# Taking the gather steps' products right behind the projection's piece of each tick, on TensorE

## The chip, the cores and the metric

The kernel runs on one core of a Trainium2 chip. The metric is the time of one execution on the device in microseconds. The kernel before takes 2178.06 us, the median of 3 runs (2177.06 to 2178.52).

## The reference

One step of a hybrid decoder layer over 512 prompt tokens and 32 sample tokens (8 sequences of 4), in float32. Cut to what matters here:

```
z = rms_norm(x) @ w_in                  # q, k, v, conv GLU, branch gates
A = conv branch (depthwise, width 31, LayerNorm, swish, projection)
B = dilated attention, 3 groups x 8 heads x 64, projected
x1 = x + (sig(gA) * A + sig(gB) * B) @ w_out
h  = rms_norm(x1)
# PEER: 8 heads, product keys, 16 experts per head and token
q = h @ w_peer_q;  s = q . sub_keys;  idx, g = top 16 of (top 16 + top 16)
a[t, k] = h[t] . expert_u[idx[t, k]]
y = x1 + sum_k g[t, k] * gelu(a[t, k]) * expert_v[idx[t, k]]
```

Each token picks 8 x 16 experts of 16384. A row of `expert_uv` holds an expert's u and v side by side (2048 floats, 8 KB).

## The kernel before, in words

The tokens are five tiles: prompt tiles 0 to 3 of 128 rows, and the 32 sample rows. They go through the layer in two phases: first tiles 0, 1 and the sample tile, then tiles 2 and 3. The PEER part is cut into 544 **gather steps** (`ST`). A step has 128 (token, expert) pairs, and five engines in turn work on it:

- POOL starts an indirect DMA (L1113) that fetches 128 rows of `expert_uv`, 1 MB, into one of `RING` = 6 slots of `ring`. It may do so when the product of the step six before has freed the slot (`v_used`).
- DVE multiplies the u halves by the tokens' rows and sums them: `dots` (L1961).
- ACT makes `by_pick` (L1519), takes the GELU (`gel`, L1523), and makes `fold` (L1526), a 128 x 32 matrix that carries each row's weight to its token.
- TensorE multiplies `fold` by the v halves into `acc` (L1353), four matmuls of 256 columns that the profile shows as eight records. This is the **step's product**; it sends `v_used`.

The steps of tiles 0, 1 and the sample tile run beside phase 2, which computes the projections, convolution and attention of tiles 2 and 3. The last 272 steps run alone, behind it.

What every engine does when is written out in advance. `plan()` makes a list of **ticks** (`TICKS`), 508 of them, 267 in phase 1. A tick holds one piece of a projection, `mm` (two k-slices of 512 or 384 columns, `multiply`, L1181), and the small tasks that are due then, sorted by `RANK`. Every engine walks the same list and does its own share. On TensorE the tasks named below are XT, Q, T, H, MT, HT, QT (transposes into the bank `t`; T turns attention scores, L1407, H turns head outputs, L1420, MT, HT and QT are L1448, L1464 and L1474), S (attention scores, L1206), O (weighted sums, L1216), P (spreads a head's picks, L1315), W and C (shifts, L1289 and L1293, and products of the convolution, L1304), L1 and L2 (sums for the LayerNorm, L1430), SC (key scores, L1483).

`MARK[n]` is the number of steps whose products TensorE has taken by the end of tick n. It grows by 0 to 4 a tick in phase 2, mostly by 1. DVE and ACT go ahead of it: at the end of tick n they have done their share of steps up to `MARK[n]` + 2 (`LEAD_V`, `LEAD_A`; `lead()`). POOL has started gathers up to `MARK[n - 1]` + 6 when it begins tick n, and then does the small powers of the tick (L1078, L1079), which wait for DVE. On TensorE, `steps_upto(MARK[n])` stands at the end of the tick: the piece, then the tasks, then the products.

Of the kernel before, what the change touches and what calls it, by code (L numbers as in the profile page):

```python
# [184 lines left out]
def fin_before(t, b):  # L185

    of = [f for f, (_, u, c) in enumerate(FIN) if c == b and STEP_TILES.index(u) < STEP_TILES.index(t)]
    return of[-1] if of else None
# [14 lines left out]
LEAD_V, LEAD_A = 2, 2  # L203
# [215 lines left out]
def step_marks():  # L419

    cost = np.array([sum(map(pe_cost, tick)) + 0.1 for tick in TICKS])
    marks = [0] * len(TICKS)
    early = np.cumsum(cost[START + 7:ENDS[0]])
    for n in range(START + 7, ENDS[0]):
        marks[n] = min(16, int(early[n - START - 7] / 3.2))
    lo, hi = marks[ENDS[0] - 1], BASE[2] - LAG
    rest = np.cumsum(cost[ENDS[0]:])
    for n in range(ENDS[0], len(TICKS)):  # L430
        marks[n] = lo + int((hi - lo) * rest[n - ENDS[0]] / rest[-1] + 1e-9)
    return marks


MARK = step_marks()
# [172 lines left out]
def lead(n, by):  # L608

    return MARK[n] + by if MARK[n] else 0  # L610
# [5 lines left out]
def program(nc, a, sc):  # L616
    with ExitStack() as ctx:
# [100 lines left out]
        def conv_out(k):  # L718
            return feat("y", NT) if k == NT else yT[:, :, :]

        def squares(k):
            return feat("sq", NT) if k == NT else kvr[:, 2 * D:4 * D].rearrange("p (c t) -> p c t", c=DC)
# [13 lines left out]
        def gates(t, q):  # L736
            return gtd[:, q, :] if t == NT else gate_slot(t, q)
# [4 lines left out]
        def turned_q(t):  # L742
            return qpTd if t == NT else hoT[:, t % 2, :, :]
# [42 lines left out]
        def own_rows(j):  # L786

            return ident[:, SUB * j:SUB * (j + 1)]
# [36 lines left out]
        def _(eng):  # L825
# [30 lines left out]
            def load_scores(q):  # L856
                _, t, h = ITEMS[q]
                m, n = tile_rows(t), heads_at_once(t)
                if q:
                    eng.wait_ge(half_done, q)  # L860
                for j in range(h // 2, (h + n + 1) // 2):
                    i = sco_at[t, j]
                    eng.wait_ge(sco_out[i % 2], 16 * (i // 2 + 1))
                for k in range(n):
                    eng.dma_start(sco2[m * k:m * (k + 1), :], sc["sc"][t][0:m, 2 * KEYS * (h + k):2 * KEYS * (h + k + 1)]).then_inc(sco_in, 16)
# [31 lines left out]
            def store(f):  # L897
                _, t, b = FIN[f]
                eng.wait_ge(y_ready, f + 1)
                n = 1 if t == NT else 2  # L900
                rows = bank_rows(ys if t == NT else a["y_p"][0], t, b)
                for c in range(QUAD):
                    eng.dma_start(rows[:, :, 256 * c:256 * (c + 1)], xg[SUB * c:SUB * (c + 1), f % 2, 0:n, :]).then_inc(y_out[f % 2], 16)
# [240 lines left out]
        def _(eng):  # L1144
# [163 lines left out]
            def spread(q):  # L1308

                bank_free(eng, OB, [o_free, o_free], ("P", q))  # L1310
                eng.wait_ge(ig_ready, q + 1)
                for r in range(QUAD):
                    by = igm[:, :, :, PER_HEAD * r:PER_HEAD * (r + 1)].rearrange("p j w s -> p (j w) s")
                    to = ob[SUB * r:SUB * (r + 1), 0:2 * PER_HEAD * QUAD].rearrange("p (x s) -> p x s", s=PER_HEAD)
                    mm = eng.matmul(to, cst[:, C_FOLD:C_FOLD + SUB], by, start=True, stop=True)  # L1315
                mm.then_inc(o_ready, 1)

            def copy_rows(n, t, j):

                if n:  # L1320
                    eng.wait_ge(rep_ready, n)
                else:
                    eng.wait_ge(h2_ready, NTH["N1", 3] + 1)
                    for u in USES[-2:]:
                        freed(eng, ZB, z_free, u)
                for q in range(2):
                    for c in range(QUAD):
                        mm = eng.matmul(zb[q][SUB * c:SUB * (c + 1), :], own_rows(j), h2s[:, t % 2, 512 * q:512 * (q + 1)], start=True, stop=True)
                mm.then_inc(rep_made, 1)
# [3 lines left out]
            def steps_upto(last):  # L1333
                for i in range(done[0], last):
                    if i in TAIL_PICKS:
                        spread(TAIL_PICKS[i])
                    for made in MADE.get(i, ()):
                        copy_rows(*made)
                    t, h, j, s = ST[i]
                    b, col = j // 2, 256 * (j % 2)  # L1340
                    if h == 0 and s == 0 and J_ORDER[t].index(j) % 2 == 0:
                        f = fin_before(t, b)
                        if f is not None:
                            eng.wait_ge(y_ready, f + 1)
                        eng.matmul(acc[b][:, :], zeros, cst[:, 0:512], start=True, stop=False)
                        if t in PAIRS[1]:
                            eng.wait_ge(h2_ready, NTH["N1", t] + 1)
                            for k in (2 * b, 2 * b + 1):
                                for c in range(QUAD):
                                    eng.matmul(acc[b][SUB * c:SUB * (c + 1), 256 * (k % 2):256 * (k % 2) + 256], own_rows(k), x1s[:, t % 2, 256 * c:256 * (c + 1)], start=False, stop=False)  # L1350
                    eng.wait_ge(fold_ready, i + 1)
                    for c in range(QUAD):
                        mm = eng.matmul(acc[b][SUB * c:SUB * (c + 1), col:col + 256], fold[:, i % 4, :], ring[:, i % RING, D + 256 * c:D + 256 * (c + 1)],  # L1353
                                        start=False, stop=(i == FIN[FIN_NO[t, b]][0]))
                    mm.then_inc(v_used, 1)
                done[0] = max(done[0], last)

            eng.wait_ge(c_in, 32)
            for n, tick in enumerate(TICKS):
                if n == ENDS["glu", 0, 3]:  # L1360
                    eng.wait_ge(rest_in, 16)
                for v in tick:
                    if v[0] == "mm":
                        multiply(*v[1:])
                    elif v[0] == "XT":
# [5 lines left out]
                        for j in range(4):  # L1371
                            mm = eng.transpose(tpb[:, P * j:P * j + m], rows[:, 512 * q + P * j:512 * q + P * (j + 1)], cst[0:m, C_ID:C_ID + m])
                        mm.then_inc(tp_ready, 1)
                    elif v[0] == "U":
# [4 lines left out]
                        if t == NT:  # L1379
                            for r in range(QUAD):  # L1380
                                lo = 64 * (r % 2)
                                mm = eng.matmul(tpb[lo:lo + 64, P * (r // 2):P * (r // 2) + SMP], ub[:, i % 2, 0:64], ident[:, SMP * r:SMP * (r + 1)], start=True, stop=True)
                        else:
                            for j in range(2):
                                mm = eng.transpose(tpb[:, P * j:P * (j + 1)], ub[:, i % 2, P * j:P * (j + 1)], ident)
                        mm.then_inc(tp_ready, 1)
                    elif v[0] == "Q":
# [3 lines left out]
                        if t == NT:  # L1391
                            w = NG * SMP
                            mm = eng.transpose(tpb[:, 0:w], qkrd[0:w, ty, :], cst[0:w, C_ID:C_ID + w])
                        else:
                            for g in range(NG):
                                mm = eng.transpose(tpb[:, P * g:P * (g + 1)], qkr[:, t % 2, ty, P * g:P * (g + 1)], ident)
# [4 lines left out]
                    elif v[0] == "T":  # L1401
# [4 lines left out]
                        for j in range(4 * q, min(nb, 4 * q + 4)):  # L1406
                            mm = eng.transpose(tpb[:, P * (j - 4 * q):P * (j - 4 * q + 1)], s_sb[:, XN[x] % 2, P * j:P * (j + 1)], ident)  # L1407
# [13 lines left out]
                    elif v[0] == "L1":  # L1421
# [7 lines left out]
                        for c in range(DC):  # L1429
                            mm = eng.matmul(sbk[SB.bank(v)][:, 0:m], ones, conv_out(k)[:, c, :], start=(c == 0), stop=(c == DC - 1))  # L1430
                        mm.then_inc(s_ready, 1)
                    elif v[0] == "L2":
# [4 lines left out]
                        for c in range(DC):  # L1437
                            mm = eng.matmul(sbk[SB.bank(v)][:, 0:m], ones, squares(k)[:, c, :], start=(c == 0), stop=(c == DC - 1))
                        mm.then_inc(s_ready, 1)
                    elif v[0] == "MT":  # L1440
# [3 lines left out]
                        if t == NT:  # L1444
                            mm = eng.transpose(tpb[:, 0:P], gtd[:, 2 * half, :], ident)
                        else:
                            for j in range(4):
                                mm = eng.transpose(tpb[:, P * j:P * (j + 1)], gates(t, 2 * half)[:, P * j:P * (j + 1)], ident)  # L1448
                        mm.then_inc(tp_ready, 1)
                    elif v[0] == "ND":  # L1450
                        turn(v)
                        eng.wait_ge(n_sq, NTH["N0", NT] + 1)
                        for c in range(QUAD):
                            mm = eng.matmul(tpb[SMP * c:SMP * (c + 1), 0:1], cst[:, C_FOLD:C_FOLD + SMP], xss[:, 1, 0:1], start=True, stop=True)
                        mm.then_inc(tp_ready, 1)
                    elif v[0] == "HT":
# [3 lines left out]
                        if t == NT:  # L1460
                            mm = eng.transpose(tpb[:, 0:P], h2d[:, P * q:P * (q + 1)], ident)
                        else:
                            for j in range(4):
                                mm = eng.transpose(tpb[:, P * j:P * (j + 1)], h2s[:, t % 2, 512 * q + P * j:512 * q + P * (j + 1)], ident)  # L1464
                        mm.then_inc(tp_ready, 1)
                    elif v[0] == "QT":
# [3 lines left out]
                        if t == NT:  # L1470
                            mm = eng.transpose(tpb[:, 0:P], qsd, ident)
                        else:
                            for b in range(4):
                                mm = eng.transpose(tpb[:, P * b:P * (b + 1)], qs[:, k_at[t, j] % 2, P * b:P * (b + 1)], ident)  # L1474
                        mm.then_inc(tp_ready, 1)
                    elif v[0] == "SC":
# [5 lines left out]
                        for b in range(4):  # L1482
                            mm = eng.matmul(sbk[SB.bank(v)][0:m, P * b:P * (b + 1)], turned_q(t)[:, b, :], skT[:, 4 * j + b, :], start=True, stop=True)  # L1483
# [9 lines left out]
                    elif v[0] == "DH":  # L1493
# [3 lines left out]
                        for c in range(HP):  # L1497
                            mm = eng.matmul(tpb[:, SMP // 2 * c:SMP // 2 * (c + 1)], own[:, P * c:P * (c + 1)], smp[:, K_SUM:K_SUM + SMP // 2], start=True, stop=True)
# [728 lines left out]
```

## Time and profile before

| | |
|---|---|
| median of 3 runs | 2178.06 us (2177.06 to 2178.52) |
| the profiled execution's own time | 2179.98 us |
| its span, first to last instruction | 2178.1 us |
| busy PE, DVE, ACT, POOL | 1620.5 (74%), 1409.0 (65%), 846.7 (39%), 799.1 us (37%) |
| gathers (`ring<-in_expert_uv`) | 544, median 11.5 us from issue to landing |
| DMA over the span | 745.14 MB, mean 342 GB/s |

All times are microseconds from the start of the span. PE is TensorE's matmuls, PEld its weight loads, which run ahead beside the matmuls. "Idle before" is the time in which an engine did nothing ahead of an instruction, with what ended it. The granted clock is 1.00 at 2.4 GHz and 0.50 at 1.2 GHz. The chain of waits goes back from the last instruction, at each step to what released it.

### The profile page before, as it was taken

How to read it: one execution, taken by the hardware profiler on the slowest of the kernel's cores; microseconds unless marked ns; L12 is line 12 of the kernel's file. 1: busy time of each engine (PE TensorE's matmuls, PEld its weight loads, DVE VectorE, ACT ScalarE, POOL GpSimd, SP SyncE). 2: the span in 40 equal slices, each digit the busy share in tenths (PEclk: the TensorE clock that was granted, in tenths of full speed). 3: DMA queues.
4: the chain of work that ended last, by engine and by line, in shares of the span. 5: the costliest groups of instructions: out<-in, count | busy, mean ns of one | idle time of the engine just before them, and what ended most of it. 6: DMA issues, size and time to landing. Idle time of an engine off the chain costs nothing.

```text
span 2178.1 us, 33399 instructions
## 1 busy us (share of the span) xinstructions
PE 1620.5 (74%) x11692; PEld 743.6 (34%) x11692; DVE 1409.0 (65%) x3339; ACT 846.7 (39%) x2418; POOL 799.1 (37%) x713
## 2 busy tenths in 40 slices
PE   7989999898998987778788989986544445444343
PEld 3555655354444443434443433332100001100000
DVE  2577766124558687877777666446776776776774
ACT  2122333102554434545456652334333333333332
POOL 1254200001323254443443333334455555455553
PEclk9999999999999998988899999998655555655555
DMA  5333466837999898899999999999999999999998
GB/s 189 143 114 114 171 213 239 308 136 266 390 417 368 343 374 359 334 383 362 372 373 408 381 391 407 399 407 398 421 421 418 421 410 407 415 418 416 421 411 347
DMA packets 125794, 745.14 MB, mean 342 GB/s; under 512 B 15892, under 2 KB 39052, under 8 KB 47916
## 3 DMA queue, kind: packets, MB, share of 16 engines
q0 software_dynamic: 78336, 570.46, 64.7%
q1 hardware_dynamic: 47292, 172.55, 21.2%
q8 instruction: 93, 1.52, 0.3%
q14 instruction: 73, 0.60, 0.1%
HBM read 727.36 MB, written 16.44 MB: 342 GB/s over the span
## 4 chain that ended last, share of the span: by engine, by line
PE 35%; DMA 29%; DVE 22%; issue 7%; ACT 5%; POOL 2%; SPq 0%; DVEq 0%; ACTq 0%; POOLq 0%
DMA ring<-in_expert_uv,pick 27%; PE z L1181 20%; DVE ring L1961 8%; PE acc L1353 4%; PE z L1187 2%; PE o L1216 1%; POOL ring L1113 1%; PE s L1206 1%; DVE ti L1844 1%; DVE ti L1847 1%; DVE tmp L2032 1%; DVE nm L2058 1%; PE t L1407 1%; ACT fold L1526 1%; PE o L1269 1%
## 5 line engine op out<-in xcount | busy, mean ns | idle before, releaser
L1113 POOL DMA_INDIRECT ring<-in_expert_uv,pick x544 | 667.8, 1227 | 866.4 <-PE acc L1353 792.9
L1961 DVE CUSTOM_DVE_ANT_0 ring<-ring,rep 128x1024 f32<-128x1024 f32 x544 | 664.4, 1226 | 371.4 <-DMA ring<-in_expert_uv,pick 337.1
L1353 PE MATMUL acc<-ring,fold 128*32 128x256 f32 x4352 | 454.4, 509 | 410.0 <-ACT fold L1526 409.2
L1181 PE MATMUL z<-wts,hT 128*128 128x384 f32 (+1 forms) x1408 | 607.2, 569 | 5.2 <-ACT hT L1572 2.6
L1523 ACT ACTIVATE gel<-dots 128x1 f32<-128x1 f32 x544 | 109.6, 201 | 763.0 <-DVE dots L1961 762.3
L1353 PEld LDWEIGHTS acc<-ring,fold 128*32 128x32 f32 x4352 | 107.4, 125 | 726.7 <-ACT fold L1526 650.8
L1181 PEld LDWEIGHTS z<-wts,hT 128*128 128x128 f32 x1408 | 260.0, 199 | 256.3 <-issue 191.6
L1181 PE MATMUL z<-wts,yT 128*128 128x512 f32 x384 | 189.0, 628 | 11.9 <-ACT yT L1722 7.6
L1526 ACT ACTIVATE fold<-by_pick,gel 128x32 f32<-128x32 f32 x544 | 174.8, 321 | 18.0
L1519 ACT ACTIVATE by_pick<-cst,pick 128x32 f32<-128x32 f32 x544 | 167.2, 307 | 0.0
L1836 DVE SCALAR_TENSOR_TENSOR yT<-uT,vec,yT 128x256 f32<-128x256 f32 x240 | 107.8, 500 | 2.3
L1181 PEld LDWEIGHTS z<-wts,yT 128*128 128x128 f32 x384 | 69.9, 197 | 97.5 <-issue 97.4
L1078 POOL TENSOR_SCALAR xss<-xss 128x1 f32<-128x1 f32 (+1 forms) x10 | 1.9, 189 | 252.9 <-ACT kvr L1737 221.9
L1078 POOL TENSOR_SCALAR ssq<-ssq 128x6 f32<-128x6 f32 (+1 forms) x40 | 20.5, 514 | 167.2 <-DVE ssq L2016 166.4
L1523 ACT ACT_TABLE_LOAD x63 | 80.8, 1283 | 1.1
L1407 PE MATMUL t<-cst,sx 128*128 128x128 f32 x216 | 39.9, 306 | 42.2 <-ACT hoT L1541 18.5
L1216 PE MATMUL o<-kvr,pt 128*128 128x64 f32 x432 | 58.5, 293 | 12.8 <-DVEq L1921 7.2
L1216 PEld LDWEIGHTS o<-kvr,pt 128*128 128x128 f32 x432 | 58.2, 211 | 23.5 <-issue 12.3
L2048 DVE SCALAR_TENSOR_TENSOR sx<-s,cst 128x512 f32<-128x512 f32 (+3 forms) x72 | 36.8, 553 | 44.9 <-PE s L1206 44.5
L1541 ACT ACTIVATE pt<-t 128x512 f32<-128x512 f32 (+2 forms) x64 | 33.5, 523 | 61.6 <-PE t L1407 61.6
L1079 POOL TENSOR_TENSOR ssq<-ssq,half_m 128x6 f32<-128x6 f32 (+1 forms) x40 | 52.8, 1320 | 3.5 <-POOL ssq L1078 0.2
L1677 ACT ACTIVATE sx<-sx,nm 128x384 f32<-128x384 f32 (+3 forms) x32 | 32.5, 1015 | 48.1 <-DVE nm L2059 47.9
(256 smaller groups left out, 1686.7 us busy)
## 6 DMA issues: line engine op xcount, KB each, us to landing
wts<-in_w_qkv SPq DMA_DIRECT2D x24, 1536.0 KB, 7.7
wts<-in_w_glu SPq DMA_DIRECT2D x8, 2048.0 KB, 12.2
wts<-in_w_gate SPq DMA_DIRECT2D x8, 2048.0 KB, 12.4
wts<-in_w_wq SPq DMA_DIRECT2D x8, 2048.0 KB, 11.1
ring<-in_k_cache SPq DMA_DIRECT2D x16, 768.0 KB, 7.3
ring<-in_v_cache SPq DMA_DIRECT2D x16, 768.0 KB, 8.0
ring<-in_expert_uv,pick POOLq DMA_INDIRECT x544, 11.5
wts<-in_w_cp SPq DMA_DIRECT2D x4, 2048.0 KB, 11.1
```

Of the source, the lines that this page charges most:

```text
L1079: return eng.tensor_tensor(to, to, half_m[0:m, 0:w], ALU.pow)
L1113: eng.indirect_dma_start(ring[:, i % RING, :], None, a["expert_uv"], bass.IndirectOffsetOnAxis(picks(i, 0).bitcast(U32), 0)).then_inc(row_ ...
L1181: mm = eng.matmul(bank[:, 0:w], of[:, k, :], rows[:, k, :], start=(k == 0), stop=(k == depth - 1))
L1187: mm = eng.matmul(to, of[:, k, :], by, start=(k == 0), stop=(k == depth - 1))
L1216: mm = eng.matmul(ob[:, 0:HD], pt[:, P * j:P * (j + 1)], vv[:, hp % 2, u, P * g + HD * w:P * g + HD * (w + 1)], start=(j == 0), stop=(j == ...
L1353: mm = eng.matmul(acc[b][SUB * c:SUB * (c + 1), col:col + 256], fold[:, i % 4, :], ring[:, i % RING, D + 256 * c:D + 256 * (c + 1)], start ...
L1407: mm = eng.transpose(tpb[:, P * (j - 4 * q):P * (j - 4 * q + 1)], s_sb[:, XN[x] % 2, P * j:P * (j + 1)], ident)
L1519: eng.activation(by_pick[:, i % 2, :], cst[:, C_FOLD:C_FOLD + SUB], ACT.Copy, scale=picks(i, 1)).then_inc(by_ready, 1)
L1523: eng.activation(gel[:, i % 4:i % 4 + 1], dots[:, i % 4:i % 4 + 1], ACT.Gelu).then_inc(gel_ready, 1)
L1526: eng.activation(fold[:, i % 4, :], by_pick[:, i % 2, :], ACT.Copy, scale=gel[:, i % 4:i % 4 + 1]).then_inc(fold_ready, 1)
L1836: ins = eng.scalar_tensor_tensor(out=out, in0=src, scalar=cw[:, c, tap:tap + 1], in1=out, op0=ALU.mult, op1=ALU.add)
L1961: eng.tensor_tensor_reduce(u, u, rep[:, j, :], 1.0, 0.0, ALU.mult, ALU.add, dots[:, i % 4:i % 4 + 1]).then_inc(dot_ready, 1)
```

## The change

In TensorE's loop over the ticks, the products of a tick's steps are issued right behind the tick's last `mm`, ahead of its tasks. They go as far as `MARK[n]`, but no further than `MARK[n - 1]` + 2, up to where DVE and ACT have worked by the end of the tick before. Any more products of the tick, and all of a tick without tasks, come at its end, where they were. The instructions are the same ones; DVE, ACT, POOL and SP have the same order as before.

```diff
--- before.py
+++ after.py
@@ -1359,7 +1359,10 @@
             for n, tick in enumerate(TICKS):
                 if n == ENDS["glu", 0, 3]:
                     eng.wait_ge(rest_in, 16)
-                for v in tick:
+                behind = sum(v[0] == "mm" for v in tick)
+                for at, v in enumerate(tick):
+                    if at == behind and n:
+                        steps_upto(min(MARK[n], lead(n - 1, min(LEAD_V, LEAD_A))))
                     if v[0] == "mm":
                         multiply(*v[1:])
                     elif v[0] == "XT":
```

The lines of TensorE's part from L1362 on, and of all engines behind it, are numbered 3 higher afterwards. Three places on TensorE show the new order; `z` is a projection's piece, `acc<-ring,fold` are products, four matmuls each.

TensorE before, in the attention of phase 2, the tick with the first scores (S) of a head of tile 2:

```order
L1181 MATMUL z<-wts,hT 128x384 x2
L1420 MATMUL t<-cst,ho 128x128
L1206 MATMUL s<-kvr,qTs 128x384 x2
L1206 MATMUL s<-kvr,qTs 128x128 x2
L1353 MATMUL acc<-ring,fold 32x256 x4
L1181 MATMUL z<-wts,hT 128x384 x2
```

The same tick in the change:

```order
L1181 MATMUL z<-wts,hT 128x384 x2
L1353 MATMUL acc<-ring,fold 32x256 x4
L1423 MATMUL t<-cst,ho 128x128
L1206 MATMUL s<-kvr,qTs 128x384 x2
L1206 MATMUL s<-kvr,qTs 128x128 x2
L1181 MATMUL z<-wts,hT 128x384 x2
```

The one product of the tick has moved ahead of the head output's transpose and the scores.

TensorE before, at the end of the attention, the tick with the LayerNorm's first sums (L1430):

```order
L1181 MATMUL z<-wts,hT 128x512 x2
L1315 MATMUL o<-cand,cst 32x32 x4
L1420 MATMUL t<-cst,ho 128x128
L1430 MATMUL s<-yT,cst 128x256 x8
L1353 MATMUL acc<-ring,fold 32x256 x8
```

The same tick in the change:

```order
L1181 MATMUL z<-wts,hT 128x512 x2
L1353 MATMUL acc<-ring,fold 32x256 x8
L1315 MATMUL o<-cand,cst 32x32 x4
L1423 MATMUL t<-cst,ho 128x128
L1433 MATMUL s<-yT,cst 128x256 x8
```

Both products have moved ahead of three tasks.

TensorE before, in the convolution of phase 2, a tick with a spread of picks and a group of the convolution's products (L1304):

```order
L1181 MATMUL z<-wts,hT 128x512 x2
L1315 MATMUL o<-cand,cst 32x32 x4
L1304 MATMUL o<-uT,qTs 32x256 x32
L1353 MATMUL acc<-ring,fold 32x256 x8
L1181 MATMUL z<-wts,hT 128x512 x2
```

The same tick in the change:

```order
L1181 MATMUL z<-wts,hT 128x512 x2
L1353 MATMUL acc<-ring,fold 32x256 x8
L1315 MATMUL o<-cand,cst 32x32 x4
L1307 MATMUL o<-uT,qTs 32x256 x32
L1181 MATMUL z<-wts,hT 128x512 x2
```

The picks and the convolution's products now stand behind the folds of two steps.

## Rows read from the trace of the kernel before

**Rows 1.** Stretches of phase 2 and the tail; the last three columns: granted clock, DMA share, GB/s.

```profile
core 0: us, PE busy (x) PEld busy (x) DVE busy (x) ACT busy (x) POOL busy (x), PEclk, DMA share, GB/s
627.00:812.00 185.00, 162.05 (x1930) 79.56 (x1929) 133.48 (x321) 85.11 (x240) 68.10 (x62) 0.95 0.94 368
812.00:1240.00 428.00, 341.48 (x2075) 177.92 (x2079) 329.14 (x801) 228.87 (x570) 169.62 (x145) 0.89 0.94 371
1240.00:1490.00 250.00, 219.74 (x1094) 90.38 (x1090) 135.81 (x276) 97.80 (x288) 90.48 (x80) 0.95 1.00 404
1556.00:2160.00 604.00, 269.10 (x2116) 58.64 (x2116) 435.05 (x1068) 221.02 (x781) 313.25 (x239) 0.52 1.01 416
```

**Rows 2.** Waits in 627:1490: us in total, times, longest us.

```profile
POOL ring L1113 <- PE acc L1353: 429.4, 160, 10.3
...
DVE ring L1961 <- DMA ring<-in_expert_uv,pick: 139.6, 83, 6.8
POOL ssq L1078 <- DVE ssq L2016: 70.7, 16, 7.7
PEld acc L1353 <- ACT fold L1526: 68.9, 56, 4.8
...
PE acc L1353 <- ACT fold L1526: 37.0, 30, 4.3
```

**Rows 3.** TensorE's turns of scores in 627:1490: busy us, mean ns, idle us before them.

```profile
L1407 PE MATMUL t<-cst,sx 128*128 128x128 f32 x144 | 27.6, 319 | 40.7 <-ACT hoT L1541 17.0 <-ACT kvr L1541 12.3 <-ACT sx L1677 9.4
```

**Rows 4.** The chain that ended last: start us, us, what; products, gathers, tasks ahead of them.

```profile
633.11 14.23 DMA ring<-in_expert_uv,pick
...
1033.04 1.07 PE s L1206 x8
1034.11 0.61 PE acc L1353 x8
...
1099.67 0.66 PE t L1407 x4
...
1139.76 1.08 PE s L1206 x12
...
1210.08 2.18 PE o L1216 x20
...
1236.35 3.46 PE s L1430 x16
...
1374.84 0.63 PE t L1464 x4
...
1402.71 0.89 PE s L1483 x8
...
1429.23 0.89 PE s L1483 x8
```

**Rows 5.** TensorE in order of time, ahead of the chain's first gather.

```profile
628.50 0.26 PE L1289 MATMUL t<-cst,qTs 32*32 32x31 f32 x8 [1.39 <-DVE ub L2008]
...
629.92 1.05 PE L1353 MATMUL acc<-ring,fold 128*32 128x256 f32 x16
```

**Rows 6.** The same chain where a task's wait stands in it, first and last of five.

```profile
1094.35 0.66 PE t L1407 x4
...
1450.30 0.63 PE t L1474 x4
```

**Rows 7.** TensorE in order of time: two products behind the chain's C task, and its S.

```profile
741.75 1.05 PE L1353 MATMUL acc<-ring,fold 128*32 128x256 f32 x16
...
1082.11 1.93 PE L1353 MATMUL acc<-ring,fold 128*32 128x256 f32 x16
```

**Rows 8.** TensorE in one tick: scores, then two products that waited for their folds.

```profile
966.63 0.70 PE L1206 MATMUL s<-kvr,qTs 64*128 64x256 f32 x4
967.67 0.64 PE L1353 MATMUL acc<-ring,fold 128*32 128x256 f32 x8 [0.34 <-ACT fold L1526]
972.59 0.66 PE L1353 MATMUL acc<-ring,fold 128*32 128x256 f32 x4 [4.28 <-ACT fold L1526]
```

**Rows 9.** DVE in order of time, in the tick of rows 8: the mask of those scores.

```profile
971.86 0.75 DVE L2048 SCALAR_TENSOR_TENSOR sx<-s,cst 128x256 f32<-128x256 f32 x2
```

## The prediction

> **What bounds the kernel now.** Read the stretches first [rows 1]. From 1556 us on, only gather steps are left: the DMA engines are busy all the time and move 416 GB/s. Nothing in that tail changes, its 272 steps are the same, so what phase 2 gains or loses reaches the end one for one. In phase 2 no engine is full. In the attention (812 to 1240 us) TensorE is busy 341 of 428 us, DVE 329, and the DMA moves 371 GB/s; in the convolution before it 368, in the gates and output projections behind it 404. So phase 2 runs on waits that go round between engines, and the next view is who waits for whom.
>
> Over 627 to 1490 us POOL waits 429.4 us, at 160 of its gathers, for a product on TensorE to free a slot [rows 2]: a product sooner is a gather started sooner. DVE waits 139.6 us for rows to land, 83 times, 1.7 us each. On TensorE the products wait 37.0 us for folds, 30 times. The longest of TensorE's other waits is that of the turns of scores, 40.7 us [rows 3]. As they stand ahead of a tick's products, these wait with them.
>
> The third view is the chain that ended last. Between 627 and 1490 us nineteen gathers lie on it. Three start when POOL comes out of its small powers, which wait for DVE, 70.7 us in all [rows 2]; sixteen start from a product. Of these sixteen, four products stand in ticks without tasks, two waited for their folds, and ten stand behind tasks. Only the ten can start sooner. One of them, at 1170 us, pays for it in the tick before, where two products would go ahead of the weighted sum that the chain comes from, and counts nothing. Nine are left.
>
> **The change, part by part.** No instruction is added or taken away, and no DMA moves; on POOL and SP the order stays. Only TensorE's order changes, in the 123 ticks of phase 2 that have both products and tasks on TensorE, 174 products. Two things follow from each: the product's slot is freed sooner, and the tasks come later.
>
> *Gathers that start sooner.* For each of the nine, the gain is the time of the tasks that now come behind. The first product stands behind shifts: 1.39 us of waiting and the 1.42 us from 628.50 to 629.92 [rows 5], 2.81 us; its gather is the chain's first [rows 4]. The other eight are the tasks' own rows [rows 4]: scores 1.07, turn 0.66, scores 1.08, weighted sum 2.18, LayerNorm sums 3.46, turn 0.63, key scores twice 0.89. Sum: 13.7 us. I take half, 6.8 us, for two reasons that rows show: the DMA share is 0.94 to 1.00 [rows 1], so a gather that starts sooner shares the engines with those before it; and DVE waits only 1.7 us for a row on average [rows 2], less than the larger of these gains.
>
> *Waits that are filled.* At five other places the chain has a task that TensorE waited for, with a product behind it that was ready, the first at 1094 and the last at 1450 us [rows 6]. Now the product is done in the wait. Two products take 1.05 us [rows 7], one 0.53: 5 x 0.53 = 2.6 us, in full.
>
> *Tasks that come later.* Where the chain goes from a task to DVE or ACT, the products ahead of it are a loss. There are four such places: two shifts behind one product each (at 690 and 731 us), 2 x 0.53; the convolution's products at 737 us behind two, 1.05; scores at 1081 us behind two at the low clock, 1.93 [rows 7]. Sum: 4.0 us, in full. Elsewhere tasks come later by one or two products as well, but scores and turns by the same amount, so the way from scores to turn in a later tick is not longer.
>
> *Products that wait ahead of tasks.* One tick shows the case to fear [rows 8]. The scores ran at 966.63, the two products behind them waited for folds until 967.67 and 972.59. Now these scores come behind 972.59. Here DVE took the scores up only at 971.86 [rows 9], because it was itself waiting for rows, so most of it is covered. What of this costs is the one price that the trace doesn't show. From below: nothing, since TensorE's wait for folds just changes its place in the tick. From above: the weight loads of the products, which run ahead of the matmuls, wait 68.9 us for folds and the matmuls 37.0 [rows 2]; the difference, 31.9 us, is what earlier matmuls cover now, projection pieces and tasks. If the tasks' cover is all of it, 31.9 us are lost. I take nothing in the sum, by that mask, and half of 31.9 for the range, since the pieces still cover their part.
>
> **Sum.** -6.8 - 2.6 + 4.0 = -5.4 us. The profiled execution took 2179.98 us, 1.9 us over its span and 1.9 over the median of the runs; against itself it would come to 2174.6, against the median of 2178.06 to 2172.7 us. A measurement of this kernel can tell about 0.2%, 4.4 us, from no change, so this is just beyond that.
>
> **The rivals.**
>
> *A, slower: the fold is not there.* A product that goes first makes the whole tick wait for it. DVE and ACT finish the second step of a tick only at the end of the tick before, and then TensorE has just one piece in between. If half to all of the 31.9 us comes out as waiting, with scores and turns behind it, and DVE then waits for the scores, the time goes to 2178.06 - 5.4 + 16 to 32, about 2189 to 2204; I price it at 2190. It decides once more than 5.4 us, a sixth of the 31.9, is lost. For it: 56 waits of the weight loads, twice as many as the matmuls'. Against it: most folds were ready, the products waited at 30 of 250, and TensorE's wait for a late fold is often followed by one for a turn that it would only shorten.
>
> *B, no change: DVE sets the pace.* DVE is busy 329 of 428 us, and its row waits lie in runs in which rows come as fast as the DMA brings them. Then gathers that start sooner only lie in the ring longer, and gains and losses cancel: 2178, within 4 us.
>
> *C, much faster.* Slots are freed sooner at 174 products, not just at nine. Going from 371 to 416 GB/s [rows 1] in the 613 us up to 1240 would be worth 66 us; a third of it gives 2156. Against it: the three gathers that wait for POOL's small powers, and the last stretch with its DMA share of 1.00.
>
> *D, the clock.* The granted clock is 0.89 in the attention [rows 1]: a share of 0.22 of 428 us, 94 us, at 1.2 GHz, and two products take 1.93 instead of 1.05 us there [rows 7]. It fell behind waits of TensorE of some microseconds, as that of 4.28 us at 967 us [rows 8]. If longer waits at products brought it to 0.85, 34 us more would run at 1.2 GHz, some 14 us at TensorE's share of 80%: 2187. The Trainium skill (TensorE: Matmul & The Clock Gate, section "Loop structure matters more than you think") speaks against this change: matmuls should stay back to back, and a loop that waits for a DMA ahead of each matmul leaves the engine cold. By that rule D would hold, as each product hangs on a gather; the trace agrees in that the clock is lowest in the stretch with the most waits. But the waits for turns, longer in sum than those for folds, get shorter.
>
> That the change does nothing is excluded by the order of instructions; the limit of two steps a tick only keeps third and fourth products where they were.
>
> **How the numbers follow.** Forecast (2166 to 2174 us): 0.37. C and what lies towards it: 0.10. B: 0.27. A: 0.19. D: 0.07. So faster by over 0.2% is 0.47, within 0.2% is 0.27, slower is 0.26. The range leaves out a tenth at either side: it begins near C, 2155, and ends at half of the unknown price with no gain, 2178 + 16 = 2194. The likeliest case's own range is 2166 to 2174.
>
> **What would show it.** Right: POOL's wait for products falls below 429 us, DVE's for rows from 139.6 to about 130, the turns' wait from 40.7 to below 38, the tail begins some 5 us sooner with an unchanged rate. TensorE's wait for folds may rise to 45 or 50 us. Wrong towards A: the folds' wait goes beyond 60 us, DVE's wait for scores grows, and phase 2 is longer. Wrong towards B: POOL's and TensorE's waits change by as much as I say, and the tail still begins at the same time. Wrong towards D: the clock in the attention falls below 0.87.

## The result and the profile after

The change is slower: 2196.82 us, the median of five runs (2196.5 to 2202.72), against 2178.06 us. The ratio is 1.009, with a 95% interval of 1.0071 to 1.0109. The forecast was 2172.7 us with a range up to 2194; it came out as rival A.

Stretches first, cut at the same pieces of the program in both kernels: the convolution (ticks 276 to 320), the attention (321 to 419), the gates and output projections (420 to 497). Before:

```profile
625.00:813.00 188.00, 164.97 (x1945) 80.60 (x1944) 134.89 (x324) 86.55 (x242) 68.84 (x62) 0.95 0.94 368
813.00:1243.00 430.00, 343.56 (x2088) 178.53 (x2084) 331.03 (x804) 231.56 (x576) 171.19 (x145) 0.89 0.94 371
1243.00:1471.00 228.00, 203.84 (x979) 83.22 (x972) 120.21 (x239) 86.48 (x255) 78.94 (x72) 0.96 1.00 402
```

After, with the tail as the last row (columns as in [rows 1]):

```profile
622.50:814.70 192.20, 167.82 (x1945) 79.72 (x1944) 134.27 (x324) 86.71 (x242) 72.03 (x63) 0.95 0.93 364
814.70:1261.60 446.90, 352.16 (x2087) 179.78 (x2085) 329.80 (x804) 231.98 (x576) 160.47 (x146) 0.88 0.91 356
1261.60:1490.10 228.50, 203.88 (x975) 81.83 (x971) 120.79 (x241) 87.22 (x257) 81.08 (x70) 0.95 1.00 402
1573.00:2177.00 604.00, 266.97 (x2116) 57.90 (x2116) 435.95 (x1068) 221.25 (x781) 314.77 (x240) 0.52 1.01 417
```

The attention takes 446.9 us instead of 430, the convolution 4.2 more, the rest of phase 2 the same. The tail keeps its rate. So the loss is one of the attention; 2.5 of the convolution's 4.2 us were gained ahead of it (622.5 instead of 625). DVE does the same work there (331 and 330 us busy), and the DMA falls from 371 to 356 GB/s.

The waits of 627 to 1490 us, which answer to [rows 2]:

```profile
POOL ring L1113 <- PE acc L1353: 441.2, 172, 9.6
...
PEld acc L1353 <- ACT fold L1529: 180.0, 125, 5.4
...
DVE ring L1964 <- DMA ring<-in_expert_uv,pick: 108.0, 62, 7.7
PE acc L1353 <- ACT fold L1529: 100.1, 60, 4.8
...
ACT pt L1544 <- PE t L1410: 56.4, 27, 6.8
DVE sx L2051 <- PE s L1206: 48.8, 17, 5.7
```

The two lines of before, in the same window, that [rows 2] doesn't show:

```profile
ACT pt L1541 <- PE t L1407: 31.4, 21, 5.1
...
DVE sx L2048 <- PE s L1206: 16.5, 7, 5.5
```

TensorE's wait for folds went from 37.0 to 100.1 us, at 60 products instead of 30. DVE's wait for scores, 16.5 us before at 7 places, is 48.8 at 17. These two and the longer attention are the signs that the prediction gave for rival A. Of the waits that were to fall, two did: rows 139.6 to 108.0, and the turns (to compare with [rows 3]) 40.7 to 21.5, in the line below. The third did not: POOL's wait for products was to fall below 429 us and rose from 429.4 to 441.2.

```profile
L1410 PE MATMUL t<-cst,sx 128*128 128x128 f32 x144 | 28.7, 327 | 21.5 <-ACT hoT L1544 10.3 <-ACT kvr L1544 4.7 <-ACT sx L1680 4.3
```

The chain that ended last shows what holds the attention now. Before, 10 of its rows there are gathers, 124.8 us; now 5, 68.6 us (each count with one that reaches over the edge). In place of the others stand rows like these, in ticks 330 to 332, three ticks with scores in a row (small rows between them are left out):

```profile
857.75 1.20 PE acc L1353 x16
...
859.53 1.08 PE s L1206 x4
...
861.25 0.68 DVE sx L2051
861.93 1.13 DVE ring L1964
...
863.07 1.14 DVE ring L1964
...
864.48 0.33 ACT fold L1529
...
864.86 1.03 PE acc L1353 x8
865.89 2.03 PE s L1206 x8
...
868.63 0.68 DVE sx L2051
869.31 1.13 DVE ring L1964
...
870.45 1.14 DVE ring L1964
...
872.24 0.64 PE acc L1353 x8
```

Read it as a ring: products, scores, the mask of the scores on DVE (`sx`), the dots of two steps (`ring`, DVE's steps stand behind its tasks), and by way of ACT's folds the next tick's products, which now stand ahead of the next scores. Before, those products stood behind the next scores, so a turn of the ring took two ticks. Now one turn takes 7.1 us (857.75 to 864.86), the next 7.4. The masks on DVE in order of time, after:

```profile
860.64 1.29 DVE L2051 SCALAR_TENSOR_TENSOR sx<-s,cst 128x512 f32<-128x512 f32 x2 [5.73 <-PE s L1206]
...
868.02 1.29 DVE L2051 SCALAR_TENSOR_TENSOR sx<-s,cst 128x512 f32<-128x512 f32 x2 [1.64 <-PE s L1206]
...
875.77 0.76 DVE L2051 SCALAR_TENSOR_TENSOR sx<-s,cst 128x256 f32<-128x256 f32 x2 [4.17 <-PE s L1206]
```

And the same three before:

```profile
855.54 1.29 DVE L2048 SCALAR_TENSOR_TENSOR sx<-s,cst 128x512 f32<-128x512 f32 x2 [5.45 <-PE s L1206]
...
861.32 1.29 DVE L2048 SCALAR_TENSOR_TENSOR sx<-s,cst 128x512 f32<-128x512 f32 x2
...
864.87 0.75 DVE L2048 SCALAR_TENSOR_TENSOR sx<-s,cst 128x256 f32<-128x256 f32 x2
```

Before, the second and third scores were there when DVE came to them: 9.3 us from the first mask to the third, now 15.1.

### The profile page after: what moved, and what is told of

The parts are those of the page before. It is cut to its first block, busy times and chain, and to the rows that moved or that the text cites. A ratio compares the mean times of both kernels' runs of the same rounds, so it can differ in the third digit from the quotient of the medians.

```text
span 2195.0 us, 33399 instructions
## 1 busy us (share of the span) xinstructions
PE 1628.7 (74%) x11692; PEld 739.9 (34%) x11692; DVE 1407.1 (64%) x3339; ACT 847.3 (39%) x2418; POOL 794.7 (36%) x713
## 4 chain that ended last, share of the span: by engine, by line
PE 40%; DMA 25%; DVE 20%; issue 8%; ACT 5%; POOL 2%; SPq 0%; DVEq 0%; ACTq 0%; POOLq 0%
DMA ring<-in_expert_uv,pick 24%; PE z L1181 22%; DVE ring L1964 8%; PE acc L1353 6%; PE o L1216 2%; PE z L1187 2%; PE s L1206 1%; ACT fold L1529 1%; PE t L1410 1%; ACT gel L1526 1%; PE o L1304 1%; DVE tmp L2035 1%; DVE nm L2061 1%; PE s L1486 1%; DVE ti L1847 1%
## 5 line engine op out<-in xcount | busy, mean ns | idle before, releaser
L1181 PE MATMUL z<-wts,hT 128*128 128x384 f32 (+1 forms) x1408 | 600.1, 564 | 4.9 <-ACT hT L1575 2.6
L1353 PEld LDWEIGHTS acc<-ring,fold 128*32 128x32 f32 x4352 | 102.2, 124 | 864.6 <-ACT fold L1529 778.4
L1216 PE MATMUL o<-kvr,pt 128*128 128x64 f32 x432 | 63.1, 307 | 2.0 <-DVEq L1924 2.0
```

Source lines behind the costliest of these rows:

```text
L1181: mm = eng.matmul(bank[:, 0:w], of[:, k, :], rows[:, k, :], start=(k == 0), stop=(k == depth - 1))
L1216: mm = eng.matmul(ob[:, 0:HD], pt[:, P * j:P * (j + 1)], vv[:, hp % 2, u, P * g + HD * w:P * g + HD * (w + 1)], start=(j == 0), stop=(j == ...
```

## The experiments

The theories: **F**, the loss is the wait for folds that are not made yet when the piece ends; **T**, it is that the tasks come later by the products' own time; later **L**, a late fold costs where it closes the ring above, through the scores (the loop). Diffs are against the change, of the line that takes products early (`steps_upto(min(MARK[n], lead(n - 1, min(LEAD_V, LEAD_A))))` under `if at == behind and n:`). Ratios are to the kernel before, which took 2178.46, 2178.25, 2176.94 and 2178.51 us beside the four groups of runs.

**wait_only.** The wait moves, the products don't.

```diff
-                        steps_upto(min(MARK[n], lead(n - 1, min(LEAD_V, LEAD_A))))
+                        early = min(MARK[n], lead(n - 1, min(LEAD_V, LEAD_A)))
+                        if early > MARK[n - 1]:
+                            eng.wait_ge(fold_ready, early)
```

> TensorE waits behind the piece for the folds of the products that the change takes early, but the products themselves stay behind the tasks, as before. Theory F (the loss is the wait for folds that are not made yet when the piece ends): nothing is gained and the whole loss stays, 2195 to 2203 us, and the scores wait of DVE stays near 49 us. Rival T (the loss is that the tasks come later by the products' own time, 0.5 to 1.9 us a tick): the products no longer stand ahead of the tasks, so within 4 us of 2178.

Measured 2198.94 us, 1.0083 (1.0068 to 1.0097), and DVE waits 44.7 us for scores. The wait alone makes the whole loss; T falls. Its attention, though, loses in another way than the change's:

```profile
817.00:1263.00 446.00, 358.39 (x2084) 187.47 (x2082) 331.57 (x805) 232.75 (x576) 170.00 (x145) 0.86 0.91 357
```

The granted clock is 0.86, and the matmuls take some 15 us more than before, of 16 us that the attention is longer. Rival D had put its sign at a clock below 0.87.

**old_folds.** Only products whose folds are a tick older.

```diff
-                    if at == behind and n:
-                        steps_upto(min(MARK[n], lead(n - 1, min(LEAD_V, LEAD_A))))
+                    if at == behind and n > 1:
+                        steps_upto(min(MARK[n], lead(n - 2, min(LEAD_V, LEAD_A))))
```

> The change with one tick more of age: early products only up to MARK[n - 2] + 2, whose folds ACT made by the end of the tick before last. 116 of the 188 early products of the change still go first. Theory F: the loss is gone and the gain stays, 2170 to 2178 us; TensorE's wait for folds falls from 100 us to below 45. Rival T: 116 of 188 of the loss of 18.8 us stays, 2188 to 2192 us.

The 188 are 176 products of phase 2, where the prediction counted 174, and 12 at the end of phase 1. Measured 2171.75 us, 0.9971 (0.9958 to 0.9984): faster than both kernels, as F has it. The second number was missed: TensorE still waits 63.4 us for folds in 627 to 1490 us. Not every such wait costs time, then. This is the question of the later runs.

**attention_only** and **elsewhere.** The change in the ticks 321 to 419 alone, and everywhere but there.

```diff
-                    if at == behind and n:
+                    if at == behind and 321 <= n < 420:
```

> The change in the ticks 321 to 419 alone (the attention of tiles 2 and 3, from 813 to 1240 us). The traces of before and after drift apart by some 17 us there and by 1 to 4 us elsewhere; if these add up, 2194 to 2200 us. If the loss in the attention needs what the change did ahead of it (other slots free, another lag between the engines), it is below 2190.

```diff
-                    if at == behind and n:
+                    if at == behind and n and not 321 <= n < 420:
```

> The change everywhere but in the ticks 321 to 419. By the drift of the traces 3 us gained up to 627 us, 4 lost in the convolution, 1 lost behind the attention: 2176 to 2182 us, no difference that can be told. If the terms of the prediction hold where folds are ready, up to 5 us faster: 2173.

Measured 2197.73 us, 1.0079 (1.0065 to 1.0093), and 2181.9 us, 1.0017 (1.0 to 1.0033). The attention alone accounts for the loss.

**old_elsewhere** and **older_folds.** The older folds outside the attention only; and folds two ticks older than the change's, everywhere.

```diff
-                    if at == behind and n:
-                        steps_upto(min(MARK[n], lead(n - 1, min(LEAD_V, LEAD_A))))
+                    if at == behind and n > 1 and not 321 <= n < 420:
+                        steps_upto(min(MARK[n], lead(n - 2, min(LEAD_V, LEAD_A))))
```

> Products whose folds are a tick older (up to MARK[n - 2] + 2) go first, but only outside the ticks 321 to 419; the attention has the order of before. In the trace of old_folds the kernel was 8.0 us ahead of before at tick 318 and 4.6 us at tick 420. Theory F (what counts is whether the fold is there): the 8 us stay, 2167 to 2172 us. Rival B (DVE sets the pace in the attention, so that what is gained ahead of it is lost in it): 2175 to 2179 us.

```diff
-                    if at == behind and n:
-                        steps_upto(min(MARK[n], lead(n - 1, min(LEAD_V, LEAD_A))))
+                    if at == behind and n > 2:
+                        steps_upto(min(MARK[n], lead(n - 3, min(LEAD_V, LEAD_A))))
```

> Two ticks more of age than the change: early products only up to MARK[n - 3] + 2; 39 products go first instead of 188. In old_folds TensorE still waited 27 us for folds in the attention at products of that kind, so theory F expects the fold waits near those of before (37 us), but little gain is left either: a third of the products for a third of the gain of 6.7 us, 2174 to 2178 us. If it is below 2171, the attention's late folds cost old_folds more than the trace's drift says.

Measured 2172.53 us, 0.9977 (0.996 to 0.9993), and 2172.97 us, 0.9976 (0.9961 to 0.9991). Both are faster than before and can't be told from old_folds. The first lies half a microsecond above F's range; in its trace, that of its fastest run, the lead of the convolution is kept through the attention. The second gains as much as old_folds with a third of its products (39 of 116), which was not expected: more early products are not more gain.

**ahead3_before** and **ahead3_change.** DVE and ACT go three steps ahead of `MARK` instead of two, with before's order and with the change's. A line that places the picks keeps its 2.

```diff
-LEAD_V, LEAD_A = 2, 2
+LEAD_V, LEAD_A = 3, 3
...
-        n = START if q == 0 else next((n for n in range(START, len(TICKS)) if MARK[n] + LEAD_V > at + PIECES - 1), len(TICKS)) + 2
+        n = START if q == 0 else next((n for n in range(START, len(TICKS)) if MARK[n] + 2 > at + PIECES - 1), len(TICKS)) + 2
...
-                        steps_upto(min(MARK[n], lead(n - 1, min(LEAD_V, LEAD_A))))
+                        steps_upto(min(MARK[n], lead(n - 1, 2)))
```

The last pair stands in ahead3_change alone.

> The kernel before with DVE and ACT three steps ahead of MARK instead of two, TensorE's order as before. Folds are made one step sooner, but rows are wanted one step sooner too, with the same 6 slots: DVE's wait for rows should rise from 140 us, and the tasks of DVE come later. 2178 to 2195 us; if fold waits on TensorE (37 us) were what holds phase 2, 2165 to 2172.

> As ahead3_before, with the change's order on TensorE (early products up to MARK[n - 1] + 2, now one step behind what DVE and ACT have done). The edit is the change itself, only the folds are older. Theory F: no loss against ahead3_before, 0 to 8 us faster than it, and TensorE's wait for folds below 60 us. Rival T (the order itself costs): 12 to 20 us slower than ahead3_before, as the change is than before.

Measured 2225.83 us, 1.0209 (1.0184 to 1.0233), and 2197.62 us, 1.009 (1.007 to 1.0111). With folds one step older the same edit **gains** 28 us, 1.3%, where it lost 0.9%. The sign is F's, the size is not: 0 to 8 us were expected. Waits of ahead3_before, from tick 276 to 498:

```profile
DVE ring L1961 <- DMA ring<-in_expert_uv,pick: 191.2, 104, 7.6
...
PE acc L1353 <- ACT fold L1526: 18.1, 7, 5.9
```

and of ahead3_change:

```profile
DVE ring L1964 <- DMA ring<-in_expert_uv,pick: 158.1, 89, 7.4
...
PE acc L1353 <- ACT fold L1529: 32.9, 24, 3.3
```

With three steps of lead DVE lacks rows (135.0 us of waiting in the same ticks before, 191.2 here). The order takes 33 us of row waits away for 15 us more of waiting for folds. That a slot freed sooner is worth more where rows are short would explain the size; it is not shown.

**scores_only** and **no_scores.** The attention has 20 ticks with scores (S) among its 99. The table comes from the traces: the time from each tick's first piece matmul to the next tick's, and TensorE's wait for folds ahead of products, summed over the 20 ticks and over the other 79. Each row is one execution, up to 3.5 us from the median of its runs.

| kernel | 20 ticks with S, us | other 79, us | fold waits, 20 | fold waits, 79 |
|---|---|---|---|---|
| before | 113.9 | 316.2 | 16.6 | 7.8 |
| the change | 133.8 | 313.1 | 34.8 | 36.6 |
| old_folds | 108.4 | 325.3 | 13.1 | 32.6 |
| scores_only | 137.0 | 302.9 | 38.9 | 7.2 |
| no_scores | 108.3 | 322.3 | 11.3 | 40.2 |
| scores_first | 109.0 | 322.5 | 9.8 | 41.2 |
| attention_only | 137.9 | 312.2 | 33.1 | 38.8 |
| elsewhere | 120.8 | 313.5 | 21.9 | 8.6 |

From before to the change, the ticks with scores grew by 19.9 us, while the others, with 28.8 us more of fold waits, took 3.1 us less. In the row "elsewhere" the attention has the order of before, and its 20 ticks still took 6.9 us more: so much the split moves with what comes in from the ticks ahead. The 19.9 us are clear of that, the 3.1 are not.

Not all of the 19.9 us is standing still. In the 20 ticks TensorE was idle 35.4 us instead of 25.4, and its matmuls, the same ones, took 98.4 us instead of 88.5. The granted clock was at 1.2 GHz for some 31 us of these ticks instead of 14; by that difference, an estimate, up to 8 of the 9.9 us are the clock's. In wait_only the 20 ticks took 123.6 us and the others 322.8, so there the ticks with scores hold only 9.7 of 16.3 us.

```diff
-                    if at == behind and n:
+                    if at == behind and n and any(u[0] == "S" for u in tick):
```

> The change only in the 20 ticks of phase 2 that have a scores task S, 35 of its 188 early products. From before to after these 20 ticks grew from 113.9 to 133.8 us in the traces, all others of the attention shrank by 3. Theory L (a loop of one tick: the fold is late, so the scores are late, so DVE masks them late and makes the next products' dots late): the whole loss comes from these ticks, 2193 to 2200 us. Rival F alone (each late fold costs its own wait, wherever it stands): TensorE's fold waits grew by 18 us in these ticks and by 45 elsewhere, so a third of the loss, 2182 to 2186 us.

```diff
-                    if at == behind and n:
+                    if at == behind and n and not any(u[0] == "S" for u in tick):
```

> The change everywhere but in those 20 ticks, 153 of its 188 early products. Theory L: none of the loss is left, 2172 to 2182 us (elsewhere had 3.4 us more than before, the attention's other ticks 3 us less). Rival F alone: two thirds of the loss stay, 2188 to 2192 us.

Measured 2188.86 us, 1.005 (1.0035 to 1.0066), and 2179.71 us, 1.0016 (1.0004 to 1.0029). 35 of 188 early products make some 12 us of loss, the other 153 some 3. no_scores is where L put it and far from F's 2188 to 2192; scores_only is between the two. The table says why it isn't more: its ticks with scores grew by 23.1 us, and the others then took 13.3 less, so part is given back. In the change, with early products in those ticks too, only 3.1 came back; that this is why the two don't add up to the change's 19 us is argued, not shown.

**scores_first.** The change in full, only the scores stand first of a tick's tasks, ahead of the early products. So they also pass the tick's turns and weighted sums, behind which they stood before.

```diff
                 behind = sum(v[0] == "mm" for v in tick)
+                if n >= ENDS[0]:
+                    tick = sorted(tick, key=lambda v: 0 if v[0] == "mm" else 1 if v[0] == "S" else 2)
+                    behind = sum(v[0] in ("mm", "S") for v in tick)
```

> The change in full, all 188 products early, but in the 20 ticks with scores the scores stand right behind the piece, ahead of the early products; turns, weighted sums and picks of these ticks still come behind them. Only the link from a late fold to the scores is cut. Theory L (the loop goes over the scores): as no_scores, 2173 to 2184 us, and DVE's wait for scores falls from 48.8 to below 25 us. If a fold wait in these ticks costs its own length whatever stands behind it: as the change, 2190 to 2200 us.

Measured 2186.22 us, 1.0041 (1.0027 to 1.0054): 11 us less than the change, and 2 above L's range. Its wait of DVE for scores, from tick 276 to 498, beside that for folds:

```profile
PE acc L1353 <- ACT fold L1532: 80.2, 54, 6.4
...
ACT pt L1547 <- PE t L1413: 60.4, 27, 6.1
...
DVE sx L2054 <- PE s L1206: 13.5, 7, 4.1
```

and its attention:

```profile
815.00:1246.00 431.00, 349.04 (x2084) 178.67 (x2082) 330.03 (x804) 231.70 (x575) 170.81 (x147) 0.87 0.95 369
```

With the link to the scores cut, TensorE still waits 80 us for folds, and the attention is back at 431 us. A second ring would go over the turns, since ACT's folds stand behind its copies of them (`pt`); it is not what held the attention, for ACT's wait for turns is 60.4 us here and was 56.4 in the change. The ring through the scores is what made it longer. No run has before's order with the scores first, so what their passing the other tasks gives by itself is not known; no_scores, which leaves these ticks as they were before, comes to 108.3 us in them, against 109.0. Of the 7.7 us that stay in the median its profiled execution, the fastest of its runs, shows only 3.0 in the span, 1.7 of them ahead of the attention, so that rest isn't placed.

**old_no_scores.** Older folds, and none early in ticks with scores: the line of old_folds with the condition of no_scores.

> Both lessons together: early products only up to MARK[n - 2] + 2, and none in the 20 ticks with scores; 107 products go first. Theory L: as good as old_folds or better, 2165 to 2173 us. If the nine products that old_folds takes early ahead of scores cost nothing, no difference from its 2171.75.

Measured 2174.27 us, 0.9984 (0.9969 to 0.9998): 1.3 us above L's range, and not better than old_folds, whose older folds already keep the ring open (108.4 us in its ticks with scores).

## Why the prediction was wrong

*Where it is bound: right.* The first gather of the tail on the chain starts at 1490.9 us instead of 1471.6, later by as much as phase 2 grew, with the tail's rate as it was. Of these 19.4 us 16.9 reach the end.

*Gathers that start sooner and waits that are filled, -9.4 us: there, but not in the change.* Where folds were old enough the order gained 0.29% (old_folds, some 6 us) and, with rows short, 1.3% (ahead3). In the change itself row waits and turns' waits fell, both by more than forecast, and POOL's wait for products rose instead of falling. But the places were not mine: old_folds was 8.1 us ahead at tick 321, 6.5 of these from the convolution, and gave a part back in the attention, where five of the nine gathers lay. That its total is near my sum is no proof of the sum.

*Tasks that come later, +4.0 us: not seen as such.* wait_only moves no product and loses the same; no run prices this term by itself.

*Products that wait ahead of tasks, taken at nothing: the step that failed.* I took zero from one tick, in which DVE was late for another reason, and bounded the price at 31.9 us by the difference of two waits before. Half of that ended the range at 2194. Both hold the folds where they were and ask only how long TensorE would stand there. But the fold hangs on DVE's dots, these stand behind DVE's mask of the scores, and the scores now stand behind the product: the edit closed a ring within one tick, and the folds themselves came later. The fold waits rose by 63 us, twice the bound. By the trace the ring took 19.9 us in 20 ticks, half of it idle time of TensorE and half longer matmul time, most of that at 1.2 GHz; by the runs, cutting it in scores_first gave back 11 of the 18.8 us, and taking nothing early in those ticks, in no_scores, 16. The 79 other ticks did not get longer by their 28.8 us of fold waits. That is a balance and not a price of nothing: in scores_only, without early products there, they took 302.9 us instead of 313.1.

I had also written that scores and turns are delayed alike, so that the way from one to the other is not longer. That looked down the attention's own path and not from the scores to the dots.

*Rival A* named the mechanism, with scores behind the wait and DVE waiting for them, and its 2189 to 2204 us hold the result. Its chance of 0.19 was too low, by the same fixed folds; and that its range holds is in part luck, for it was made of the 31.9 us. *B* fell: DVE's work in the attention was the same and its row waits went down, and yet the time rose. *C* fell too, since the time went the other way. *D* took part, and its share is not separated: the clock in the attention fell only from 0.89 to 0.88, but the same matmuls took 8.6 us more of the 16.9, all of it in the ticks with scores, where they stand on the ring. In wait_only, at 0.86, the longer matmul time comes near to all that its attention lost. The clock alone does not make the change's loss: scores_first, at 0.87 and with 349 us of busy TensorE, needs 431 us. What the ring would cost at the full clock no run shows. The rule of the Trainium skill (TensorE: Matmul & The Clock Gate, section "Loop structure matters more than you think") pointed the right way, and the trace agrees in that the clock fell in the ticks where TensorE's waits grew.

## What to carry to other kernels

Before moving a wait ahead of other work, follow what it waits for back through every engine's order, and see whether that work is in it. If it is, the price is the turn of the ring, not the wait that the trace shows today. Moving early only what was made a full round before kept a gain of 0.3% here, without the ring. And a longer wait in itself proves no loss: old_folds waits 63.4 us for folds instead of 37.0 and is the faster kernel. Count the time of the stretches that have the wait.

## What was not expected

One step more of lead for DVE and ACT, with the same six slots, cost 2.1%: from tick 276 to 498 DVE waited 191.2 us for rows instead of 135.0, and in the convolution the DMA moved 346 GB/s instead of 368. The change's order brought that stretch to 381. The convolution (ticks 276 to 320) in ahead3_before:

```profile
628.50:831.00 202.50, 172.41 (x1945) 83.60 (x1943) 135.90 (x324) 86.74 (x243) 68.96 (x63) 0.91 0.88 346
```

and in ahead3_change:

```profile
628.50:811.00 182.50, 165.47 (x1942) 77.80 (x1940) 134.38 (x323) 86.50 (x242) 71.37 (x63) 0.96 0.97 381
```
